# The attention front of a two-block kernel: order of loads and products, squares folded before their sum, rope on GpSimd, weights of keys and values in buffers of their own

## The edit

SyncE issues the latents' two weight units before x, and two modulation units before the constants. ScalarE and VectorE split these weights first. The squares of features 512 to 1023 are added to those of 0 to 511 by one VectorE operation, and TensorE sums 16 tiles in place of 64, after the first four latent products. The rope of the key (once, for all tokens) and of the queries goes to GpSimd. Unit 4 gets split buffers of its own, in the space of the squares. The chunk order becomes eight q, then k, v, pe, k, v for each token tile; VectorE scales a group one normalised group later; transposes come three (pe: five) steps after their product.

```diff
-    q = [("q", 0, 0), ("q", 0, 1), ("q", 1, 0), ("q", 1, 1), ("pe", 0, 0), ("q", 2, 0), ("q", 2, 1), ("pe", 1, 0),
-         ("q", 3, 0), ("q", 3, 1), ("pe", 2, 0), ("pe", 3, 0)]
-    return q + [(kind, t, half) for t in range(TT) for half in range(2) for kind in ("k", "v")]
+    q = [("q", t, half) for t in range(TT) for half in range(2)]
+    return q + [(kind, t, half) for t in range(TT) for kind, half in (("k", 0), ("v", 0), ("pe", 0), ("k", 1), ("v", 1))]
...
+    LAST_KEY, SLOTS_TOK = ("k_pe", 0, 0), 4
+    lead = {"q": 3, "k": 3, "pe": 5}
+    flips = sorted([(place[c] + lead[c[0]], place[c], c) for c in normed] + [(13, 0, LAST_KEY)])
...
         def _(sp):
...
             mod(1)
+            ring.stream(sp, d.w_front, 2)
             sp.dma_start(m.X[:, 0:4, :], d.x[:, 0:4, :]).then_inc(s.x_first, 16)
             sp.dma_start(m.X[:, 4:8, :], d.x[:, 4:8, :]).then_inc(s.x_second, 16)
+            mod(2)
+            mod(3)
             sp.dma_start(m.CT[:, :], d.consts).then_inc(s.consts_here, 16)
-            ring.stream(sp, d.w_front, 2)
-            for n in range(2, MOD_FIRST):
+            for n in range(4, MOD_FIRST):
...
         def _(pool):
...
+            for c in normed:
+                if c[0] == "pe":
...
+                    out = tok[:, n % SLOTS_TOK, :].rearrange("p (h two f) -> p h two f", h=HEADS, two=2)
+                    pool.wait_ge(s.normed, n + 1)
...
+                    tt(a, out, each(straight[:, 0, t, :, :]), ALU.mult)
+                    tt(b[:, :, 0, :], out[:, :, 1, :], each(crossed[:, 0, t, 0, :]), ALU.mult)
+                    link(tt(b[:, :, 1, :], out[:, :, 0, :], each(crossed[:, 0, t, 1, :]), ALU.mult))
+                    tt(out, a, b, ALU.add).then_inc(s.roped, 1)
...
         def _(pe):
...
-            pe.wait_ge(s.squared, KC)
-            for t in range(TT):
-                for c in range(KC):
...
+            for c in range(4):
+                latent(c)
+            pe.wait_ge(s.consts_here, 16)
+            pe.wait_ge(s.folded, 1)
+            for t in range(TT):
+                for c in range(4):
                     mm = nc.tensor.matmul(m.psum[:, 5, t:t + 1], squares[:, c, t * P:(t + 1) * P], m.const("ones")[:, 0:1],
...
+            for c in range(4, 6):
+                latent(c)
+            for c in range(4):
+                mm = shifted(c)
+            mm.then_inc(ring.used, 1)
+            for c in range(6, KC):
+                mm = latent(c)
             mm.then_inc(s.lat_done, 1)
-            for c in range(KC):
...
+            for c in range(4, KC):
+                mm = shifted(c)
+            mm.then_inc(ring.used, 1)
...
             def product(i):
...
+                if kind in ("k", "v"):
+                    pe.wait_ge(ring.low_done, kv_unit + 1)
+                    unit = kv_h[:, :], kv_l[:, :]
...
         def _(act):
...
+            for u in range(2):
+                ring.make_high(act, u)
             act.wait_ge(s.x_first, 16)
             for c in range(4):
                 high(c)
-                square(c)
...
+            nc.scalar.activation(kv_h[:, :], ring.raw[:, kv_unit % 2, :], ACT.Copy).then_inc(ring.high_done, 1)
...
         def _(dve):
...
+            for u in range(2):
+                ring.make_low_beside(dve)
             for c in range(4):
                 low(c)
-            for u in range(2):
-                ring.make_low_beside(dve)
+            dve.wait_ge(s.squared, KC)
+            tt(squares[:, 0:4, :], squares[:, 0:4, :], squares[:, 4:8, :], ALU.add).then_inc(s.folded, 1)
...
-                link(ts(k_pe, k_pe, l_stats[:, t, 2:3], None, ALU.mult))
-                rope(None, k_pe, 1, t, 1, pair)
...
+            low_part(nc, kv_l[:, :], ring.raw[:, kv_unit % 2, :], kv_h[:, :]).then_inc(ring.low_done, 1)
...
-                if c[0] == "pe":
-                    link(tt(by_head(out, c), by_head(m.psum[:, i % 4, :], c), wide, ALU.mult))
-                    rope(out, out, 0, c[1], HEADS, pair).then_inc(s.normed, 1)
...
+                    if n:
+                        normalise(normed[n - 1])
```

More of the change, by code:

```diff
@@ L408, in phase_front @@
                                   "mod_read", *[f"mod_loaded_{k}" for k in range(MOD_SLOTS)], "v", "angles", "tables",
[L409 to L412, removed]
+                                  "squared", "folded", "x_summed", "x_root", "x_inverse", "gains", "h_high", "h_ready", "shifts",
+                                  "shift_high", "shift_ready", "bias", "bias_here", "lat_done", "lat_raw", "lat_summed", "lat_root",
+                                  "lat_inverse", "lat_tok", "lat_flip", "lat_high", "lat_low", "products", "sq", "reduced", "rooted",
+                                  "normed", "roped", "key_rope", "rope", "flipped", "evicted", "v_act", "v_dve")
         loaded = (s.mod_loaded_0, s.mod_loaded_1, s.mod_loaded_2, s.mod_loaded_3, s.mod_loaded_4, s.mod_loaded_5)
@@ L420, in phase_front @@
         pair = on_chip(nc, ctx, "rope_parts", [P, 2, S], F32)
-        squares = on_chip(nc, ctx, "x_squares", [P, KC, S], F32)
+        with ExitStack() as early:
+            squares = on_chip(nc, early, "x_squares", [P, KC, S], F32)
+        kv_h = on_chip(nc, ctx, "key_value_high", [P, UNIT], F32R)
+        kv_l = on_chip(nc, ctx, "key_value_low", [P, UNIT], F32R)
         bias = on_chip(nc, ctx, "latents_bias", [P, WIDTH], F32)
@@ L440, in phase_front @@
         flip_bank = (5, 6, 7, 4)
+        kv_unit = ring.first + 4
         @block.sync
@@ L467, in _ @@
         def _(pool):
+            link = Link(pool, s.rope)
+            tt = nc.gpsimd.tensor_tensor
             for k in range(4):
                 nc.gpsimd.memset(m.priority[:, :, k:k + 1], 4.0 - k)
+            k_pe = lat[:, :, parts[2][0]:parts[2][1]]
+            a, b = (pair[:, j, 0:TT * ROPE].rearrange("p (t two f) -> p t two f", t=TT, two=2) for j in range(2))
+            pool.wait_ge(s.lat_inverse, TT)
+            link(tt(k_pe, k_pe, l_stats[:, :, 2:3].broadcast_to([P, TT, ROPE]), ALU.mult))
+            x = k_pe.rearrange("p t (two f) -> p t two f", two=2)
+            tt(a, x, straight[:, 1, :, :, :], ALU.mult)
+            tt(b[:, :, 0, :], x[:, :, 1, :], crossed[:, 1, :, 0, :], ALU.mult)
+            link(tt(b[:, :, 1, :], x[:, :, 0, :], crossed[:, 1, :, 1, :], ALU.mult))
+            for half in range(2):
+                last = tt(lat[:, :, 384 + half * ROPE:448 + half * ROPE].rearrange("p t (two f) -> p t two f", two=2), a, b, ALU.add)
+            last.then_inc(s.key_rope, 1)
+            pool.wait_ge(s.key_rope, 1)
+            a, b = (pair[:, j, :].rearrange("p (h two f) -> p h two f", h=HEADS, two=2) for j in range(2))
+            for c in normed:
+                if c[0] == "pe":
+                    n, t = number[c], c[1]
+                    each = lambda y: y.unsqueeze(1).broadcast_to([P, HEADS] + list(y.shape[1:]))
+                    out = tok[:, n % SLOTS_TOK, :].rearrange("p (h two f) -> p h two f", h=HEADS, two=2)
+                    pool.wait_ge(s.normed, n + 1)
+                    if t:
+                        pool.wait_ge(s.roped, t)
+                    tt(a, out, each(straight[:, 0, t, :, :]), ALU.mult)
+                    tt(b[:, :, 0, :], out[:, :, 1, :], each(crossed[:, 0, t, 0, :]), ALU.mult)
+                    link(tt(b[:, :, 1, :], out[:, :, 0, :], each(crossed[:, 0, t, 1, :]), ALU.mult))
+                    tt(out, a, b, ALU.add).then_inc(s.roped, 1)
         @block.tensor
@@ L474, in _, with latent @@
                  for u in range(2)]
[L476 to L480, removed]
-            pe.wait_ge(s.squared, KC)
-            for t in range(TT):
-                for c in range(KC):
-                    mm = nc.tensor.matmul(m.psum[:, 5, t:t + 1], squares[:, c, t * P:(t + 1) * P], m.const("ones")[:, 0:1],
-                                          start=(c == 0), stop=(c == KC - 1))
-            mm.then_inc(s.x_summed, 1)
-            for c in range(KC):
+            def latent(c):
                 if c % 4 == 0:
@@ L491, in _, with shifted @@
                 for t in range(TT):
-                    mm = latent(c, t)
-            mm.then_inc(s.lat_done, 1)
[L494 to L499, removed]
+                    mm = split_matmul(nc, m.psum[:, t, 0:WIDTH], [x[:, c, t * P:(t + 1) * P] for x in m.Hs],
+                                      [x[:, c % 4, :] for x in w[c // 4]], c == 0, c == KC - 1)
+                return mm
+            def shifted(c):
+                pe.wait_ge(s.shift_ready, c // 2 + 1)
+                return split_matmul(nc, m.psum[:, 4, 0:WIDTH], [x[:, c:c + 1].broadcast_to([P, P]) for x in (sh_h, sh_l)],
+                                    [x[:, c % 4, :] for x in w[c // 4]], c == 0, c == KC - 1)
+            for c in range(4):
[4 more added lines that the diff above has]
+                for c in range(4):
+                    mm = nc.tensor.matmul(m.psum[:, 5, t:t + 1], squares[:, c, t * P:(t + 1) * P], m.const("ones")[:, 0:1],
```

(107 more changed lines are left out.)

69 lines of the change are left out of this document (37 added, 32 removed).

## The computation

```python
mod = c_act @ ada_w[i] + ada_b[i]                       # c_act = silu(c)
sh1, sc1, g1, sh2, sc2, g2 = split(mod, 6)
h = rms_norm(x, norm_mix_g) * (1 + sc1) + sh1
lat = h @ w_down                                        # 1024 -> 448
c_q, c_kv, k_pe = lat[:256], lat[256:384], lat[384:]
q  = rms_norm(c_q, q_a_g) @ w_uq                        # 8 heads of 128 + 64
kv = rms_norm(c_kv, kv_a_g) @ w_ukv                     # 8 heads of 128 + 128
q_nope = rms_norm(q[..., :128], q_norm_g[:128])
q_pe   = apply_rope(rms_norm(q[..., 128:], q_norm_g[128:]), cos, sin)
k_nope = rms_norm(kv[..., :128], k_norm_g[:128])
k_pe   = apply_rope(rms_norm(k_pe, k_norm_g[128:]), cos, sin)
v = kv[..., 128:]
# softmax attention, output product, mixture of experts, further layers
```

## Baseline

| | us |
|---|---|
| median of 3 runs (range) | 3317.81 (3315.63 to 3318.91) |
| profiled execution: its own time | 3317.88 |
| profiled execution: span | 3316.1 |
| PE busy | 3027.7 (91%) |
| DVE busy | 2080.1 (63%) |
| ACT busy | 1256.7 (38%) |
| POOL busy | 397.1 (12%) |

### Profiler output for the unedited kernel

The page is one execution under the profiler, slowest core; times in us unless marked ns, Lnnn a source line. Parts: engine busy times, 40 slices in busy tenths (PEclk is TensorE's granted clock), DMA queues, the critical chain, the costliest instruction groups (busy, mean ns, idle before and its releaser), DMA issues. The chain is left out here.

```text
span 3316.1 us, 32886 instructions
## 1 busy us (share of the span) xinstructions
PE 3027.7 (91%) x12704; PEld 2366.1 (71%) x12704; DVE 2080.1 (63%) x2444; ACT 1256.7 (38%) x1483; POOL 397.1 (12%) x103
## 2 busy tenths in 40 slices
PE   6797888879788779999899998999989999989998
PEld 5445666658566657777777877888868777868887
DVE  6665699958788836997466655566036566456631
ACT  3442467732111125875222233444132222344431
POOL 0001000014100010000000000344410000023442
PEclk8798899989888889999999999999989999999999
DMA  5124299922100022996222222322222122222222
GB/s 219 42 76 178 100 412 412 396 90 89 41 18 17 14 76 98 361 355 233 103 82 76 89 89 76 102 89 101 102 96 102 64 80 98 89 77 101 92 99 83
DMA packets 90141, 424.12 MB, mean 128 GB/s; under 512 B 10103, under 2 KB 15351, under 8 KB 62744
## 3 DMA queue, kind: packets, MB, share of 16 engines
q1 hardware_dynamic: 85400, 388.73, 32.3%
q10 hardware_dynamic: 4608, 33.56, 2.5%
HBM read 420.15 MB, written 2.10 MB: 127 GB/s over the span
## 5 line engine op out<-in xcount | busy, mean ns | idle before, releaser
L220 PE MATMUL psum<-h_high,weights_low 128*128 128x512 f32 x1856 | 736.5, 397 | 21.1 <-DVE h_low L339 8.6
L221 PE MATMUL psum<-h_high,weights_high 128*128 128x512 f32 x1856 | 730.3, 393 | 0.0
L222 PE MATMUL psum<-h_low,weights_high 128*128 128x512 f32 x1856 | 729.9, 393 | 0.0
L183 POOL TENSOR_TENSOR weights_low<-weights_raw,weights_high 128x2048 fp32r<-128x2048 f32 x84 | 392.2, 4669 | 2431.9 <-ACT weights_high L179 2431.9
L179 ACT ACTIVATE weights_high<-weights_raw 128x2048 fp32r<-128x2048 f32 x167 | 319.6, 1914 | 804.2 <-PE psum L222 775.2
L220 PEld LDWEIGHTS psum<-h_high,weights_low 128*128 128x128 f32 x1856 | 353.2, 190 | 107.6 <-issue 33.9
L221 PEld LDWEIGHTS psum<-h_high,weights_high 128*128 128x128 f32 x1856 | 353.6, 191 | 74.3 <-issue 1.4
L222 PEld LDWEIGHTS psum<-h_low,weights_high 128*128 128x128 f32 x1856 | 352.9, 190 | 74.5
L339 DVE TENSOR_TENSOR weights_low<-weights_raw,weights_high 128x2048 fp32r<-128x2048 f32 x83 | 190.1, 2292 | 322.0 <-ACT weights_high L179 322.0
L1522 DVE TENSOR_TENSOR weights_low<-more_raw,weights_high 128x1024 fp32r<-128x1024 f32 x168 | 202.3, 1223 | 14.5 <-ACT weights_high L1141 9.0
L2537 DVE SCALAR_TENSOR_TENSOR ff_tiles<-psum,params,ff_tiles 128x510 f32<-128x510 f32 (+1 forms) x176 | 123.8, 745 | 134.8 <-ACT ff_tiles L2515 128.9
(11 more groups left out here) (421 smaller groups left out, 4845.4 us busy)
## 6 DMA issues: line engine op xcount, KB each, us to landing
weights_raw<-in_moe SPq DMA_DIRECT2D x168, 512.0 KB, 6.2
more_raw<-in_moe SPq DMA_DIRECT2D x168, 512.0 KB, 6.3
weights_raw<-in_w_mix SPq DMA_DIRECT2D x76, 1024.0 KB, 4.9
weights_raw<-in_w_ffn SPq DMA_DIRECT2D x66, 1024.0 KB, 4.9
mod_weights<-in_ada_w ACTq DMA_DIRECT2D x32, 1024.0 KB, 8.1
weights_raw<-in_hy_w_in SPq DMA_DIRECT2D x12, 1024.0 KB, 4.9
mod_weights<-in_ada_w SPq DMA_DIRECT2D x8, 1024.0 KB, 22.8
mod_weights<-in_ada_w SPq DMA_DIRECT2D x16, 512.0 KB, 3.6
```

Of the source, the lines that this page charges most:

```text
L183: self.nc.gpsimd.tensor_tensor(self.low[:, g % 2, :], self.raw[:, g % 2, :], self.high[:, g % 2, :].bitcast(F32), ALU.subtract).then_inc(s ...
L220: nc.tensor.matmul(out, w[1], rhs[0], start=start, stop=False)
L221: nc.tensor.matmul(out, w[0], rhs[0], start=False, stop=False)
L222: return nc.tensor.matmul(out, w[0], rhs[1], start=False, stop=stop)
```

## Expected

The front stage was taken to be bound by its order of work, not by one engine. Terms of 7, 3 and 8 us sum to 18 us, from 3317.8 to about 3300 us, range 3289 to 3310.

## Measured

Change in run time: -0.47%.

The changed kernel takes 3302.25 us in the median (3296.76 to 3303.20, 4 runs) against 3316.72 us before (3313.10 to 3318.91, 4 runs): ratio 0.9953, 95% interval 0.9940 to 0.9967, and 14.5 us less between the medians. (The ratio is estimated from the single runs and is not exactly the quotient of the medians.) The span of the profiled execution falls from 3316.1 to 3301.4 us.

What follows compares the result with a forecast made beforehand.

Steps and rivals of the forecast that it cites:

- Term one: Front up to the latents' read-out: weights ahead of x and 16 of 64 sums bring the 64.08 us read-out some 7 us earlier.
- TensorE then waits on VectorE, which makes modulation: Front, after the sums: TensorE waits for VectorE's modulation, and a pause may cost it clock again; no separate size given.
- Term two: Between read-out and first head product: VectorE loses one weight split and the key rope, 3 us.
- Term three: Head loop of some 60 us: query rope off VectorE, weight wait gone, transpose waits shrink, less added costs; 8 us.
- the step on the lag: Head loop: the transposes' 10.5 us of waits for VectorE shrink, as a normalisation no longer waits for its own group's root.
- To the end nearly whole: After the front stage: what follows depends only on its end, so time saved should reach the kernel's end nearly whole.
- The way to slower: Head loop: GpSimd's rope takes far longer beside busy VectorE, TensorE stops and stays at half clock; 3326 us, slower 0.03.

## Review

### Why the prediction was right, and where its steps were wrong

The time came at 3302.25 us where 3300 us was predicted, and the sum of 18 us stood against 16.5 us at the entry to attention and 14.5 us at the end. Several steps behind it were wrong, and that the sum came so close is in part luck: errors cancelled inside the first term.

*Main cause.* The change shortens the chain at the front for which the whole rest of the kernel waits: TensorE adds up squares in one-column matmuls ahead of everything else, and folding eight tiles of squares to four halves them. Up to the read-out of the latents, 7.9 us were gained (64.08 to 56.21 us), and the fold of the squares makes most of it: put alone into the kernel before, it brought the read-out to 58.24 us and the kernel 5.9 us down (ratio 0.9983, 0.9974 to 0.9992); taken out of the changed kernel alone, it put the read-out back to 63.31 us. Another 3.0 us were gained from there to the first head product. In the head loop, 5.6 us were gained (63.85 to 58.26 us), by two parts against one. Each undone alone in the changed kernel, the loop took 65.14 us with the query rope back on VectorE, 62.84 us with the key and value weights back in the ring of two buffers, and 54.42 us with each tile scaled at the next step again and not one normalised tile later. What the loop gained is TensorE's rate more than its waits: its matmuls took 47.3 us before and 42.5 us after (granted clock 0.85 and 0.94), its idle time 16.6 and 15.8 us.

*Term one, 7 us predicted, 7.9 measured.* The size was right and two of its reasons were not. The prediction put it down to weights ahead of x, with products starting near 23 us instead of 36.2 us, and to 16 of 64 sums at 3.4 us. The start did come at 23.01 us. But with x loaded first and the rest kept, products start at 26.10 us and the read-out still comes at 56.53 us, with the whole kernel at 3301.77 us: the order of loads is worth nothing that these runs can tell. (One execution with the weights ahead of x kept its rate behind the sums, as the one with x first did, and read out at 54.75 us; so up to some 2 us may lie in it.) The count was wrong as well: 64 is the number of records, two for each of 32 matmuls, so the fold halves the sums. At the same rate that is 6.8 us, and 6.96 us is what 16 sums took ahead of the products. They take 3.83 us in the changed kernel, where they stand behind products at full rate. Of the 9.8 us that the sums lost, the fold thus made 6.7 and their place 3.1, all of which the prediction gave to the fold; and in the changed kernel the products behind the sums then ran at half rate for 2.85 us.

*TensorE then waits on VectorE, which makes modulation.* It did not: between 23.01 and 55.40 us it was busy all the time. What it lost there was rate, which ran at half for 5.39 us at the start and for 2.85 us after the sums. Of the four traces with this front, one (scaling not lagged) kept full rate behind the sums, and only there did a shift from VectorE keep TensorE waiting, for 1.3 us. So modulation stands close behind TensorE, but it was not what set the read-out.

*Term two, 3 us predicted, 3.03 measured.* One weight split and the key's rope left VectorE between read-out and first head product. All six traces with these parts show 10.22 or 10.23 us for this stretch, and both without them 13.25 us. Neither part was tried alone.

*Term three, 8 us predicted, 5.6 measured: the step on the lag failed.* VectorE scales a tile one normalised tile later, and the prediction let the transposes' 10.5 us of waits for VectorE shrink, since a scaling no longer waits for the root of its own group. They grew to 14.9 us. Behind a value chunk there is no other product to reduce, so a scaling that comes after the next reduction waits for a product still to be made, 5.1 us from reduction to scaling where it takes 1.4 us without the lag. With this lag alone undone the loop is 2.7 to 3.8 us shorter, more than the 2.4 us by which the term came short. The other steps held: GpSimd's rope takes 4.0 us a tile (from 93.07 to 97.08 us), as estimated, and the 5.1 us wait for the key and value weights went, and came back as 5.09 us with these weights back in the ring. Against them stood one stop of 1.9 us at 75.50 us, behind the two weight splits ahead of the loop, which is gone with the key and value split moved back.

*To the end nearly whole.* 16.5 us at the entry to attention became 14.7 us at the last operation of the trace. But the same program behind the entry took 3167.3 to 3176.2 us in eight traces, so this is as close as one pair can tell, and a part worth less than that cannot be followed to the end in it. No run shows which later phase makes the difference.

*The way to slower.* GpSimd's rope did not get longer beside a busy VectorE (1.28 us for each 512-column operation, where a quarter of the 5.37 us for 2048 columns is 1.34), and TensorE waited for it once, 2.4 us at the last tile. Where the scaling was not lagged, TensorE came sooner and waited for it 6.1 us in all.

The Trainium skill, page "GPSIMD Engine Reference", section "Elementwise — side-by-side cycle accounting", gives 4497 ns on GpSimd and 2293 ns on VectorE for an addition of 2048 fp32 elements, a factor of 1.96. The traces agree on VectorE, where the fold took 2.29 us, and show 1.86 for the rope's 512 columns (1.28 against 0.69 us).

### What to carry to other kernels

Price a change at the rate at which its stretch runs, not in instructions: 16 one-column sums cost 6.96 us on a TensorE that had stood idle and 3.83 us behind dense products, so it matters where small matmuls stand, and not only how many there are. Count them in the program, as one matmul can leave two records in the trace. An earlier start is worth only what the chain behind it can use. In a loop that passes each tile from engine to engine in order, do not put an operation that TensorE waits for behind one that needs TensorE's next product; a lag of one normalised tile is one product where every product is normalised, but two where a plain copy stands between, and there it made TensorE wait.

### What the runs showed of the hardware that was not expected

TensorE's rate at the front differs between executions of the same order of work. Four kernels have the front of the changed one: after the start 14, 14, 12 and 8 products ran at half rate, and after the 16 one-column sums 7, 8, 15 and none. (In the order of the changed kernel, the query rope on VectorE, keys and values in the ring, scaling not lagged. In the first, the clock granted after the sums was 0.50, from 39.15 to 42.00 us; in the last, products followed the sums 0.21 us apart.) The Trainium skill, page "TensorE: Matmul & The Clock Gate", section "What's actually happening", says that "the default state is throttled, and activity releases the throttle", and that the number of matmuls at the low clock varies from run to run. The traces agree with both, by the counts above.

The clock column reads 1.00 from 23.01 to 28.40 us, where the spacing of the products shows half rate; the first stretch of a trace is read better from the spacing. And the stops of 1.2 to 1.6 us in the changed kernel's loop, two for each token tile, left the granted clock at 1.00 from 89.0 to 119.9 us, while behind the stop of 5.09 us, with keys and values back in the ring, products ran at half rate. They did so too behind shorter ones, of 1.26 and 0.52 us, at 95.09 and 96.55 us, with the query rope on VectorE. So the length of a stop alone does not tell here whether the rate falls.
